# Carried sums moved between scores and triangle products in the second passes, and exps released by halves

## What was changed

In a second pass the order of TensorE's work in a step was: scores of the first bank pair, scores of the second, triangle products of both (in a batch's first step those of the first pair, and the fold of the last step, stood between the scores), carried sum, and one release of the exp of the whole step. It becomes: scores of both pairs, in the batch's first step the fold, the carried sum, then the triangles of the first pair with a release of its exp, and those of the second pair with a release of its own. ScalarE waits for each half; the counts of the semaphore `arg_rdy` double everywhere. In the second step of a batch the scores of the first pair wait for the reading of the outputs alone, and those of the second pair for the sums in bank 6. In the first step the wait for the last half of the softplus stands before the scores of the second pair.

```diff
@@ -883,7 +883,7 @@
-                    e.wait_ge(arg_rdy, bt["s0"] + bt["n"])
+                    e.wait_ge(arg_rdy, 2 * (bt["s0"] + bt["n"]))
...
@@ -1175,34 +1175,33 @@
                         e.wait_ge(lp_rdy, 2 * last + 1)
                     elif i == 1:
 
+                        if b and prev["last"]:
+                            e.wait_ge(oo_rdy, prev["ip"] + 1)
+                        elif b:
+                            e.wait_ge(oacc_rdy, oacc_no[b - 1])
+                    else:
+
+                        e.wait_ge(w_rdy, 2 * (s - 2) + 1)
+                    scores(s, z, 0, "B")
+                    if i == 0:
+                        e.wait_ge(lp_rdy, 2 * last + 2)
+                    elif i == 1:
+
                         if bt["last"]:
                             e.wait_ge(cs_rdy, cs_no[last])
                         else:
                             e.wait_ge(base_rdy, base_no[b])
-                        if b and prev["last"]:
-                            e.wait_ge(oo_rdy, prev["ip"] + 1)
-                        elif b:
-                            e.wait_ge(oacc_rdy, oacc_no[b - 1])
                         if bt["it1"] > bt["it0"]:
                             e.wait_ge(ev_rdy, bt["it1"])
                     else:
-
-                        e.wait_ge(w_rdy, 2 * (s - 2) + 1)
-                    scores(s, z, 0, "B")
-                    if i == 0:
-                        tri(s, 0)
-                        e.wait_ge(lp_rdy, 2 * last + 2)
-                        if last in fold_no:
-                            fold(last)
-                    if i > 1:
                         e.wait_ge(w_rdy, 2 * (s - 2) + 2)
                     scores(s, z, 1, "B")
-                    if i > 0:
-                        tri(s, 0)
-                    ins = tri(s, 1)
+                    if i == 0 and last in fold_no:
+                        fold(last)
                     if s in cs_no:
-                        ins = carry(s)
-                    ins.then_inc(arg_rdy, 1)
+                        carry(s)
+                    for x in range(2):
+                        tri(s, x).then_inc(arg_rdy, 1)
             for s in range(batches[-1]["s0"], len(steps)):
                 values(s)
 
@@ -1265,11 +1264,11 @@
                 s0, n = bt["s0"], bt["n"]
                 if not bt["first"]:
 
-                    e.wait_ge(arg_rdy, s0)
+                    e.wait_ge(arg_rdy, 2 * s0)
                     e.wait_ge(base_rdy, base_no[b - 1])
                     e.tensor_copy(out=CS[:, 0, :], in_=base[:]).then_inc(cs_rdy, 1)
                 elif b:
-                    e.wait_ge(arg_rdy, s0)
+                    e.wait_ge(arg_rdy, 2 * s0)
                 for i in range(1, n):
                     s = s0 + i
                     if s in item_at:
@@ -1352,8 +1351,8 @@
                 e.activation(out=warm[:, 1:2], in_=cs2[:, 0:1], func=AF.Exp)
                 for s in range(bt["s0"], bt["s0"] + bt["n"]):
                     half = steps[s]["half"]
-                    e.wait_ge(arg_rdy, s + 1)
                     for x in range(2):
+                        e.wait_ge(arg_rdy, 2 * s + x + 1)
                         e.activation(out=cols(LW[:, s % RS, x * 1024:(x + 1) * 1024], 2, half),
                                      in_=cols(second_pass_banks(s)[:, x * 1024:(x + 1) * 1024], 2, half), func=AF.Exp).then_inc(w_rdy, 1)
```

More of the change, by code:

```diff
@@ L871, in load_k @@
                     else:
-                        e.wait_ge(arg_rdy, chunks[c0]["end"])
+                        e.wait_ge(arg_rdy, 2 * chunks[c0]["end"])
                 e.dma_start(out=KT[:, sl, :].rearrange("p (g t) -> p g t", g=4)[:, :, 0:ch["m"] * 128],
@@ L955, in merge @@
                 e.tensor_tensor(out=mgv[:, tl["dc"], 0:nt], in0=m[:, a0:a0 + nt], in1=m[:, a0 + nt:a0 + 2 * nt], op=ALU.add).then_inc(mg_rdy, 1)
-            e.wait_ge(arg_rdy, batches[0]["n"])
+            e.wait_ge(arg_rdy, 2 * batches[0]["n"])
             load_ob(0)
@@ L996, in pool_prog @@
                 i = k - NWR
-                e.wait_ge(arg_rdy, bt["s0"] + min(bt["n"], 2 * i + 2))
+                e.wait_ge(arg_rdy, 2 * (bt["s0"] + min(bt["n"], 2 * i + 2)))
                 e.dma_start(out=last_w(k), in_=w_src(NTILE + k)).then_inc(ld_wl, 16)
             for h in range(2):
-                e.wait_ge(arg_rdy, chunks[kuse[len(kuse) - 4 + h][1]]["end"])
+                e.wait_ge(arg_rdy, 2 * chunks[kuse[len(kuse) - 4 + h][1]]["end"])
                 for b in range(2):
```

## The program it belongs to

```python
# q,k,v: (B, H, L, dh). A[t,s] = sigmoid(z_ts) * prod_(s<j<t) (1 - sigmoid(z_tj)), s < t.
z = jnp.einsum('bhqd,bhkd->bhqk', qb, k, preferred_element_type=jnp.float32) * scale
visible = (kpos[None, :] < qp[:, None]) & key_ok[None, :]
log_1m = jnp.where(visible, jax.nn.log_sigmoid(-z), 0.0)
later = lax.cumsum(log_1m, axis=3, reverse=True) - log_1m
w = jnp.where(visible, jnp.exp(jax.nn.log_sigmoid(z) + later), 0.0)
return jnp.einsum('bhqk,bhkd->bhqd', w.astype(v.dtype), v, preferred_element_type=jnp.float32)
```

## Baseline

| what | value |
|---|---|
| time, median of 3 runs (lowest to highest) | 1898.44 us (1895.39 to 1899.79) |
| profiled execution: its time, and the span of its slowest core | 1900.68 us, 1899.1 us |
| TensorE busy | 1715.6 us, 90% of the span |
| ScalarE busy | 1413.6 us, 74% |
| VectorE busy | 556.4 us, 29% |
| GpSimd busy | 367.0 us, 19% |
| mean granted TensorE clock, by core | 0.960 to 0.966 |
| chain that ended last | TensorE 46%, ScalarE 13% of the span |

### Its profile

The page is one execution under the profiler, slowest core; times in us unless marked ns, Lnnn a source line. Parts: engine busy times, 40 slices in busy tenths (PEclk is TensorE's granted clock), DMA queues, the critical chain, the costliest instruction groups (busy, mean ns, idle before and its releaser), DMA issues.

```text
span 1899.1 us, 38612 instructions; the slowest of 8 cores (1885.7 to 1899.1 us)
## 1 busy us (share of the span) xinstructions
PE 1715.6 (90%) x14192; PEld 733.3 (39%) x14192; DVE 556.4 (29%) x832; ACT 1413.6 (74%) x1681; POOL 367.0 (19%) x515
## 2 busy tenths in 40 slices
PE   2799999987999588998999999999989999999997
PEld 1344444432444233433334344333333343334435
DVE  2446666754111011123113031132023131222212
ACT  1356656543333389898999998999999999999991
POOL 0222222322333120012022021121001030212222
PEclk9899999999999779999999999999999999999999
DMA  6773444423444374375477375576426475657694
GB/s 168 212 217 117 163 144 137 138 79 90 152 148 132 93 161 129 111 157 105 118 192 156 102 151 134 154 159 146 120 81 139 118 151 140 137 147 132 160 194 93
DMA packets 273827, 264.89 MB, mean 139 GB/s; under 512 B 102160, under 2 KB 232336, under 8 KB 273520
## 3 DMA queue, kind: packets, MB, share of 16 engines
q1 hardware_dynamic: 166512, 176.38, 32.1%
q0 software_dynamic: 104336, 83.13, 22.3%
q10 hardware_dynamic: 2800, 2.91, 0.6%
HBM read 241.13 MB, written 42.21 MB: 149 GB/s over the span
## 4 chain that ended last, share of the span: by engine, by line
PE 46%; ACT 13%; issue 3%; DMA 1%; DVE 1%; POOL 0%; ACTq 0%; SPq 0%; POOLq 0%; DVEq 0%
PE b_Z L1019 15%; PE b_Z L1062 11%; ACT b_LW L1357 7%; PE b_Z L1093 6%; ACT b_LW L1350 6%; PE b_Z L1053 4%; PE b_Z L1073 4%; PE b_Z L1113 3%; PE b_Z L1104 3%; PE b_Z L1024 1%; DMA b_KT<-kt_d 0%; DMA f_gg<-g_d 0%; DVE b_Oacc L1306 0%; DMA b_V<-v_d 0%; ACT L1352 0%
## 5 line engine op out<-in xcount | busy, mean ns | idle before, releaser
L1350 ACT ACTIVATE b_LW<-b_Z 128x1024 bf16<-128x1024 f32 (+1 forms) x592 | 543.9, 976 | 48.6 <-PE b_Z L1019 25.1
L1357 ACT ACTIVATE b_LW<-b_Z 128x1024 bf16<-128x1024 f32 (+1 forms) x592 | 536.0, 975 | 32.2 <-PE b_Z L1073 19.3
L1019 PE MATMUL b_Z<-b_QT,b_KT 64*128 64x256 bf16 (+1 forms) x4736 | 437.8, 274 | 95.2 <-ACT b_LW L1357 35.8
L1062 PE MATMUL b_Z<-b_LW,b_cb 128*128 128x512 bf16 (+1 forms) x1184 | 297.1, 371 | 0.0
L1019 PEld LDWEIGHTS b_Z<-b_QT,b_KT 64*128 64x128 bf16 x4736 | 149.7, 95 | 364.1 <-issue 347.1
L66 PE MATMUL ps<-xwo,wt 128*128 128x512 bf16 x896 | 201.8, 386 | 14.6 <-DVE fo L529 6.4
L1280 DVE CAST b_CS<-b_Z 128x512 bf16<-128x512 f32 (+1 forms) x127 | 79.2, 624 | 338.6 <-PE b_Z L1053 338.6
L1093 PE MATMUL b_Z<-b_LW,b_V 128*64 128x256 bf16 (+1 forms) x2368 | 163.8, 282 | 5.4 <-DMA b_V<-v_d 3.1
L955 POOL TENSOR_TENSOR f_mg<-f_m 128x512 bf16<-128x512 f32 (+1 forms) x40 | 41.8, 1048 | 626.0 <-DVE f_m L1247 626.0
L1282 DVE TENSOR_TENSOR b_CS<-b_Z,b_base 128x512 bf16<-128x512 f32 x152 | 105.0, 691 | 133.8 <-PE b_Z L1053 133.8
L1062 PEld LDWEIGHTS b_Z<-b_LW,b_cb 128*128 128x128 bf16 x1184 | 92.6, 98 | 120.4 <-issue 56.3
(11 more groups left out here) (103 smaller groups left out, 1445.1 us busy)
## 6 DMA issues: line engine op xcount, KB each, us to landing
b_KT<-kt_d SPq DMA_DIRECT2D x138, 512.0 KB, 4.5
b_V<-v_d SPq DMA_DIRECT2D x69, 512.0 KB, 4.9
xs<-hT SPq DMA_DIRECT2D x15, 2048.0 KB, 13.9
wst<-w_in SPq DMA_DIRECT2D x42, 512.0 KB, 5.2
f_wr<-w_br POOLq DMA_DIRECT2D x37, 256.0 KB, 7.3
v_d<-vo POOLq DMA_DIRECT2D x65, 128.0 KB, 3.2
kt_d<-kto POOLq DMA_DIRECT2D x64, 128.0 KB, 2.0
g_d<-fo POOLq DMA_DIRECT2D x64, 128.0 KB, 2.0
```

What stands on the lines that cost most here:

```text
L1019: ins = e.matmul(z[:, c0 + lo:c0 + 256], lhsT=KT[rh * 64:(rh + 1) * 64, sl, pp * 512 + j * 128:pp * 512 + (j + 1) * 128], rhs=QT[rh * 64:( ...
L1062: ins = e.matmul(cols(z[:, g * 512:(g + 1) * 512], 1, stp["half"]), lhsT=negTri, rhs=cols(LW[:, s % RS, g * 512:(g + 1) * 512], 1, stp["ha ...
L1350: e.activation(out=cols(LW[:, s % RS, x * 1024:(x + 1) * 1024], 2, half), in_=cols(first_pass_bank(x), 2, half), func=AF.Softplus).then_in ...
L1357: e.activation(out=cols(LW[:, s % RS, x * 1024:(x + 1) * 1024], 2, half), in_=cols(second_pass_banks(s)[:, x * 1024:(x + 1) * 1024], 2, ha ...
```

## Measured

Change in run time: -1.7%.

| | before | after |
|---|---|---|
| time, median | 1897.45 us (1895.39 to 1899.79, 4 runs) | 1864.79 us (1864.12 to 1868.11, 4 runs) |
| profiled execution: its time, span of its slowest core | 1900.68 us, 1899.1 us | 1864.44 us, 1862.9 us |
| spans of the cores | 1885.7 to 1899.1 us | 1843.6 to 1862.9 us |
| TensorE busy | 1715.6 us | 1688.6 us |
| ScalarE busy | 1413.6 us | 1399.9 us |

The ratio is 0.9827, 95% interval [0.9808, 0.9845]: 33 us faster, where 4.4 us were forecast (1894.0 us, from 1898.4 us). Some executions run slower, with a lower granted clock on one die; the times and ratios in this document are of the others.

What follows compares the result with a forecast made beforehand. ScalarE was taken to set the pace of second passes, so only starts could gain: 4 us in first batches plus 1 us in later ones, 1898.4 - 5 = 1893.4, a little lost again: 1894.0 us, range 1889.0 to 1899.5.

Steps and rivals of the forecast that it cites:

- ScalarE sets the pace, 1.94 us a step, so an earlier release in the steady part is worth nothing.: Second passes past the start: 26 exps follow each other in 25.26 us, so releasing earlier there gains nothing.
- the term put at nothing: Gain from earlier release in second passes past their start, worth nothing despite 19.3 us idle before exps ended by carried sums.
- TensorE's own step is 1.83 us, shorter than ScalarE's 1.94 us.: Second passes: triangles of two steps start 1.83 us apart where nothing holds TensorE, against 1.94 us of exps.
- The starts: 0.5 us for each of eight first batches, 1 us for the later ones, 5 us in all.: Starts of second passes: first full exp some 0.4 us earlier; 0.5 us net each, 4 us, plus 1 us in later batches.
- The cost that was set against it: First step of a first batch: two triangles no longer run during the last softplus, 0.3 us for half a tile.
- All of it reaches the end.: End of second passes: the next first pass waits for the last exp, so the 5 us reach the kernel's end.
- If each change from scores to carried sums to triangles costs more than the present order.: Second-pass steps: 0.12 us more each takes TensorE past the exps' 1.94 us, about 1906 us; slower was given 0.09.

## Afterwards

### Why the prediction was wrong

**The main cause.** In the steady part of the second passes neither engine set the pace before the change, but a loop over two steps between them. A step uses the banks of the step two before. Its second half of scores waited for the last exp of that step (ended at 1215.507, scores at 1215.651), then came the four matmuls of that half, four triangles and the four carried sums (the last issued at 1216.958), and only then the first exp of the step (1217.455): 1.948 us. With the 0.921 us to the step's second exp and the 1.018 us of that exp the loop is closed: 3.887 us for two steps. TensorE's own work for two steps is 2 x 1.84 = 3.68 us, and ScalarE's four exps need no more, so TensorE stood still for some 0.2 us in every second step, waiting for ScalarE, and the exps behind it came as much later; the mean spacing of full exps was 0.971 us. The step after such a late one found its banks free early and took TensorE its own 1.84 us, which is why only every second one was late. With the carried sums ahead and the first exp released after two triangles, the loop is 0.43 us shorter, some 3.46 us, and no longer binds. TensorE now runs without a wait, 1.84 us in every steady step, and gives ScalarE a half every 0.920 us. Over the 511 such exps of a core that is 26.0 us, most of the 33 us. Both parts are needed: the new order with one release of the whole step took 1902.4 us, and the release by halves with the carried sums still last 1899.7 us, both within 0.2% of the kernel before beside them (1901.2 us), with 0.965 and 0.966 us. With the first release after three triangles the loop is some 3.67 us, still just under 3.68 us; the spacing stayed at 0.920 us and the time at 0.9827 of before. So there is a bound, and in the steady part the time changes only across it.

**"ScalarE sets the pace, 1.94 us a step, so an earlier release in the steady part is worth nothing."** This was the step that failed, and it took nearly the whole result with it: the term put at nothing measured 26.0 us. ScalarE sets the pace in neither kernel. I read 26 exps in 25.26 us with no gap on the timeline as an engine at its limit. But the recorded durations of exps, 1.02 us, overlap, and the engine can start one every 0.92 us: it had at least 5% to give. A delay of up to 0.1 us a time is hidden by the overlap, and what is left, 0.108 us, is below what the timeline shows as a gap. The Trainium skill, Perfetto Trace Analysis, section "DVE / Act Engine Instruction (TENSOR_ADD, Activation, etc)", says that the profiled window of such an instruction ends with the acknowledgement of its last write, while the next may begin to read before; the trace agrees, with records of 1.018 to 1.024 us that start 0.919 us apart.

Three numbers of the trace before spoke against it. The first is the chain of waits on the page:

```profile
PE b_Z L1019 15%; PE b_Z L1062 11%; ACT b_LW L1357 7%; PE b_Z L1093 6%; ACT b_LW L1350 6%; PE b_Z L1053 4%; PE b_Z L1073 4%; PE b_Z L1113 3%; PE b_Z L1104 3%; PE b_Z L1024 1%; DMA b_KT<-kt_d 0%; DMA f_gg<-g_d 0%; DVE b_Oacc L1306 0%; DMA b_V<-v_d 0%; ACT L1352 0%
```

It gave the triangles (L1062) 11% and the carried sums (L1073) 4% of the span, lines that run in second passes alone: some 280 us of the second passes' 564 us lay with TensorE on the chain, and the exps (L1357) had 7%. The second is the page's idle time before exps, 32.2 us, where I counted only the 19.3 us for which it names a carried sum. And a spacing of 0.97 us was measured where exps had been released late; the distance between the two exps of one step, of which the second waits for nothing, was 0.921 us.

**"TensorE's own step is 1.83 us, shorter than ScalarE's 1.94 us."** The first number held, and it is the pace after the change; the second was not ScalarE's. Two engines that need up to 1.84 us a step and hand the work to and fro need slack in the handing over as well; I compared their work and not the length of the loop.

**The starts: 0.5 us for each of eight first batches, 1 us for the later ones, 5 us in all.** This held in size. The second passes fell by 2.4 us beyond the 26.0 us, and the time between passes by 2.5 us: 4.9 us. From the last softplus to the first full exp the eight first batches won 3.4 us in all, and the first exps of the nine later ones came earlier by 1.5 us in all. How it was made up was in some measure luck: the exp of the first full step was to come 0.4 us earlier, but of the gaps in the pass of 26 exps the one before that exp fell by 0.10 us (1.29 to 1.19), and 0.21 us came from a gap among the half steps that vanished. The cost that was set against it was real where nothing paid for it: with the new order in the first two steps alone, and one release a step, the time between passes rose by 3.8 us. With the halves released on their own it fell by 2.5 us instead.

**"All of it reaches the end."** It did, and more. The first passes fell by 6.9 us, though nothing in them was changed. In the 16 of them that follow a second pass TensorE ran at 1.2 GHz instead of 2.4 GHz for 64.4 us a core before and 41.8 us after. Such stretches begin behind the end of a second pass, where TensorE has waited for the last exps. Before, the wait of 2.20 us, and a stretch that follows (its length, busy us and count of TensorE, its weight loads, VectorE, ScalarE and GpSimd, the granted clock, the share of the DMA engines, GB/s); then the wait in the new kernel:

```profile
860.11 0.29 PE L1019 MATMUL b_Z<-b_QT,b_KT 64*128 64x128 bf16 x4 [2.20 <-ACT b_LW L1357]
...
861.50:864.90 3.40, 3.40 (x23) 0.96 (x18) 0.00 (x0) 1.55 (x3) 0.00 (x0) 0.50 0.02 5
```

```profile
854.42 0.29 PE L1019 MATMUL b_Z<-b_QT,b_KT 64*128 64x128 bf16 x4 [1.75 <-ACT b_LW L1356]
```

An earlier release of the first half shortens this wait, as the last two exps of a pass start earlier behind TensorE's last matmul. It is the same at all 16 places of a kernel, and over seven kernels the time at 1.2 GHz goes with it: with waits of 2.18 to 2.20 us (the kernel before and three variants that keep the wait in the steady part) 62.1 to 64.4 us and 587.4 to 588.6 us of first passes; with 1.96 us (release after three triangles) 51.7 and 582.8 us; with 1.75 us (the new kernel) 41.8 and 580.5 us; with 1.33 us (the old order with triangles, carried sums and release pair by pair) 35.4 and 577.4 us. Whether TensorE waits in the steady part can't tell the last three apart, since it waits for no exp there in any of them. No run changed the wait at the end alone, so this part of the gain, some 7 us, is shown to go with it and not more.

**"If each change from scores to carried sums to triangles costs more than the present order."** This was to cost 0.12 us a step and give 1906 us. It doesn't: 0.54 us of scores, 0.33 us of carried sums and 0.97 us of triangles make 1.84 us in both orders. The Trainium skill, TensorEngine Tiling (Array Packing), section "Key Properties", says that a change of the tiling mode drains TensorE. The trace agrees that there is a price: carried sums start 0.31 us after the last triangle, where triangles start 0.215 us apart. The new order has as many such changes as the old one. What does cost are two more of them with the carried sums parted: with triangles and carried sums pair by pair a step took 2.26 us and the kernel 1971 us.

### What to carry to other kernels

"No gap on the timeline" is not "at its limit": take the distance between the starts of two instructions of which the second waits for nothing, and compare it with the mean distance; here 0.921 against 0.971 us over 511 exps was 26 us. The page showed some 12 us of it as idle time without a releaser and some 14 us as busy time, which fell from 536.0 to 522.0 us. That tells how much the waiting engine could give; how much of it comes back depends on the other engine, and here all of it did because TensorE's own 1.84 us a step happens to be two times 0.92 us. Where two engines hand double buffers to and fro, add up the loop (from the last reader of a buffer through its next filling to the last reader of that) and compare it with each engine's own work for as many steps, here 3.89 us with 3.68 us; only what lies between the last wait and the first release counts, so move common work ahead of it in one piece, and release by the parts in which it is read. In a steady part, moving a release helps until that bound is crossed, and then no further; the engine with the most work then sets the pace, as TensorE does here. At the starts it went on helping: release after two triangles instead of three changed no steady spacing and took 4.0 us from the second passes and the time between passes (589.1 to 585.1 us).

### What the runs showed of the hardware that I had not expected

Four matmuls of 32 rows and 512 columns in four row groups start within 0.010 us and take 0.33 us up to the next matmul; two take 0.32 us. From the start of the last matmul of a step to the start of the exp that waits for it, 0.48 to 0.50 us go by, half as long as the exp itself. And a wait of TensorE of 2.20 instead of 1.75 us at the end of each second pass went with 64.4 instead of 41.8 us at 1.2 GHz in the first passes behind it, where the kernel does the same work.
